# Both directions' decay rates of a gated delta rule computed together, between the first head's convolutions, with that head's projection ahead of them

## The chip, the cores and the metric

The kernel runs on one core of one Trainium2 chip. The metric is device time in microseconds (us) of that core for one execution. TensorE multiplies matrices, VectorE, ScalarE and GpSimd work on tiles in SBUF and PSUM, and SyncE issues most of the transfers. In the profile they are PE (PEld is its weight load), DVE, ACT, POOL and SP.

## The reference, cut to what matters

The program computes two blocks one after the other. The first is a two-layer attention and recurrence model over 528 tokens. The second takes its 512 tokens and 256 tokens of context through a bidirectional gated delta rule with 8 heads of 128, and then through a Fourier branch and a feed-forward part. The change touches only the rates of the delta rule:

```
beta = sigmoid(p[..., OFF_B:OFF_A]).reshape(b, t, N_DIR, DN_HEADS)
a = p[..., OFF_A:OFF_G].reshape(b, t, N_DIR, DN_HEADS)
g = -exp(a_log) * softplus(a + dt_bias)
...
qkv = silu(dwconv1d(p[..., OFF_Q:OFF_Z], conv_qkv))
q = l2norm(q) * DN_HEAD_DIM ** -0.5 ; k = l2norm(k)
...
gc = cumsum(chunks(g))          # within each chunk
rhs = [v * beta, k * (beta * exp(gc))] ; k_tail = k * exp(g_last - gc) ; q_head = q * exp(gc)
```

For each of 768 tokens, 2 directions and 8 heads there are four numbers: `beta`, the running sum of the log decay inside a chunk of 128 tokens (`cum`; the backward direction sums from the other end), the exponential of what is left to the chunk's end (`tails`), and `-beta * exp(cum)`.

## The kernel before, in words

Each engine has one program, written as Python functions that issue its instructions in order, with semaphore waits between engines. An engine never passes a waiting instruction. The first layers, which end at 3086 us of the span, are not touched.

The second block's input is `hT`, 1024 features by 768 tokens. The function `rates_tensor` multiplies it by the piece `ab`, a weight matrix whose 128 columns hold the `beta` and `a` features of both directions in four groups of 8, each at a multiple of 32. The result has 128 rows in two PSUM banks. Then, for one direction after the other, `rates_scalar` and `rates_vector` pass tiles of 8 rows by 768 back and forth: a sigmoid; the softplus as max(g, 0) + ln(1 + exp(-|g|)); the scan; and two exponentials. The constant `restart` makes the scan begin anew in every chunk. `rates_tensor` transposes the four results into one PSUM bank (`columns`), token by token, and VectorE copies them to `column`. Direction 1 begins once direction 0's transposes are done, which the semaphore `columns_turned` marks. The tiles `log_decay`, `softplus_work`, `tail_rows` and `restart` lie on memory that the raw head tiles use next. Therefore `delta_tensor`, `delta_vector` and `delta_scalar` begin only after all rates are done (`k.ends("rates")`), and TensorE also waits until `columns` is copied.

`delta_turns` lists the units of work in one order for all engines, and each engine issues its part of each unit. For head 0 it is: `project` for q, k and v (f32 multiplications of `hT` by three pieces of weights; the copies out of PSUM to `head_raw` go to ScalarE, VectorE, ScalarE), and then `clear` (GpSimd), three `conv` (VectorE multiplies and adds three taps, ScalarE applies SiLU), `square` and `unit` (the lengths of q and k), `tokens`, `open` and `gram` for each direction, and `eliminate`. q has 512 tokens, k and v have 768. From then on the two directions of head h alternate with the preparation of head h + 1. The rates are first read in `open` (`cum` and `beta` as rows, `column` as numbers for each token).

PSUM banks are handed out in a ring of eight (`k.turn("main", range(8))`), and `k.open` waits until the last user of a bank has been read. The weights come on SP's queue through three slots, so that a piece is loaded when the piece three before it has been multiplied. ScalarE loads a table (`ACT_TABLE_LOAD`) where the next function isn't in the one that is loaded.

In the profile all VectorE, ScalarE, TensorE and DMA instructions of these functions stand under the lines of small helpers: L202 matmul, L205 transpose, L208 activation, L211 tensor_tensor, L214 tensor_scalar, L217 scalar_tensor_tensor, L220 scan, L223 copy, L235 memset and L238 DMA.

Of the kernel before, what the change touches and what calls it, by code (L numbers as in the profile page):

```python
# [2373 lines left out]
def delta_layout(k, sp, s):  # L2374
# [6 lines left out]
    top = sp.top  # L2381
    s["log_decay"] = sp.take("log_decay", [32 + DN, T2])
    s["softplus"] = sp.take("softplus_work", [32 + DN, T2])
    s["tails"] = sp.take("tail_rows", [32 + DN, T2])
    s["restart"] = sp.take("restart", [32 + DN, T2])
    s["rate"] = sp.take("rate", [32 + DN, 1])
    sp.top = top
# [48 lines left out]

def rates_tensor(k, s):
# [15 lines left out]
    out = ("columns",)  # L2453
    for mark in k.open(out, k.turn("main", range(8))):
        pe.wait_ge(*mark)
    for d in range(2):
        part = rows_part(d)
        pe.wait_ge(*k.at("rates", d, "minus"))
        pe.wait_ge(*k.at("rates_act", d, "grown"))
        for kind, rows in ((BETA, s["beta"]), (TAIL, s["tails"]), (MINUS_BE, s["log_decay"]), (GC, s["cum"])):  # L2460
            for n in range(NCH):
                at = ((d * 4 + kind) * NCH + n) * DN
                ins = pe.transpose(k.view(out, P, at, at + DN), rows[part, n * P:(n + 1) * P], k.c["ident"][part, part])
        if d == 0:
            ins.then_inc(*k.up("columns_turned", 0))
    ins.then_inc(*k.filled(out))


def rates_source(k, n):
    i = k.index[("ab",), 0]  # L2470
    first = 512 * k.bank_of[("piece", i)]
    return k.psum[32 * n:32 * n + DN, first:first + T2]


def rates_scalar(k, s):
# [4 lines left out]
    key = ("piece", k.index[("ab",), 0])  # L2480
    ac.dma_start(s["restart"][:, :], k.t["k_restart"][0:32 + DN, :]).then_inc(*k.up("restart2_in", 0, step=16))
    ac.activation(s["rate"][:, :], c["a_log"][:, :], ACT.Exp).then_inc(*k.up("rates_act", "rate"))
    for d in range(2):
        part = rows_part(d)
        g, w, tail, cum, beta = (s[x][part, :] for x in ("log_decay", "softplus", "tails", "cum", "beta"))
        ac.wait_ge(*k.full(key))
        if d:
            ac.wait_ge(*k.at("columns_turned", 0))
        ac.activation(beta, rates_source(k, 2 * d), ACT.Sigmoid).then_inc(*k.up("rates_act", d, "beta"))
        ac.wait_ge(*k.at("rates", d, "least"))  # L2490
        ac.activation(w, w, ACT.Exp).then_inc(*k.up("rates_act"))
        ac.wait_ge(*k.now("rates_act"))
        ac.activation(w, w, ACT.Ln, bias=k.c["one"][part, :]).then_inc(*k.up("rates_act", d, "softplus"))
        ac.wait_ge(*k.at("rates", d, "tails"))
        ac.activation(tail, tail, ACT.Exp).then_inc(*k.up("rates_act"))
        ac.activation(g, cum, ACT.Exp).then_inc(*k.up("rates_act", d, "grown"))
    ahead_scalar(k, k.parts(("ab",)))
    k.leave("rates", "scalar")


def rates_vector(k, s):
# [4 lines left out]
    ve.tensor_copy(s["masks"][:, :, :], c["levels"][:, 2 * FIRST_LEVEL:2 * len(LEVELS), :]).then_inc(*k.up("masks", 0))  # L2506
    key = ("piece", k.index[("ab",), 0])
    ve.wait_ge(*k.at("restart2_in", 0))
    for d in range(2):
        part = rows_part(d)  # L2510
        g, w, tail, cum, beta = (s[x][part, :] for x in ("log_decay", "softplus", "tails", "cum", "beta"))
        if d:
            ve.wait_ge(*k.at("columns_turned", 0))
# [68 lines left out]
def delta_turns():  # L2582
    for x in range(3):
        yield ("project", 0, x)
# [1365 lines left out]
```

## Time and profile before

| what | value |
| --- | --- |
| time, median of 3 runs | 4782.89 us (4776.24 to 4792.09) |
| the profiled execution: its own time | 4803.96 us |
| the profiled execution: span | 4802.5 us |
| mean granted TensorE clock | 0.864 of full |
| PE busy | 3996.3 us (83%) |
| DVE, ACT, POOL busy | 1402.6, 1366.9, 1287.6 us |

The span runs from the first to the last instruction, and the execution's own time is 1.46 us longer. The profiled execution was 21.07 us above the median of the timed runs. The granted clock is 1.0 at 2.4 GHz and 0.5 at 1.2 GHz, and a value between is a mix of the two over the stretch.

### The profile page before, as it was taken

Reading aid. Unit: us, or ns where it says so; the run is one execution under the profiler, and the core shown is the slowest. Engines: PE = TensorE matmul, PEld = TensorE weight load, DVE = VectorE, ACT = ScalarE, POOL = GpSimd, SP = SyncE. Lnnn points to the kernel's source line nnn. Section 1 sums busy time; section 2 is a strip of 40 time slices with the busy share of each in tenths; the row PEclk is TensorE's granted clock in tenths of the full one; section 3 lists DMA queues with packets and bytes.
Section 4 is the critical chain, followed back from the end, with each engine's and each line's share of the span. In section 5 each row is a group of like instructions: output and inputs, shape, how many; then the busy total and the mean of one; then the engine's idle time right before and its main releaser. Section 6 shows DMA issues by size and latency. Waiting matters only on the chain. (4 is left out here: it accounts for less than half of the span.)

```text
span 4802.5 us, 53063 instructions
## 1 busy us (share of the span) xinstructions
PE 3996.3 (83%) x22050; PEld 3264.4 (68%) x22050; DVE 1402.6 (29%) x2428; ACT 1366.9 (28%) x2297; POOL 1287.6 (27%) x1170
## 2 busy tenths in 40 slices
PE   5689879778998879879769998379899979796998
PEld 4477668768986667768759971147776765575776
DVE  1343234430001143235520000323333331124541
ACT  3223332333222222332332210322432331223222
POOL 3101021144543211022245540011123220333553
PEclk9778779888998877789889999678889979998999
DMA  5011111242222211111232226201000001231322
GB/s 174 22 36 38 34 56 52 65 138 67 89 84 79 67 33 40 40 60 54 86 112 89 93 91 211 75 17 32 18 19 20 24 13 58 79 97 48 92 92 75
DMA packets 141772, 320.37 MB, mean 67 GB/s; under 512 B 47833, under 2 KB 59481, under 8 KB 141273
## 3 DMA queue, kind: packets, MB, share of 16 engines
q1 hardware_dynamic: 122160, 278.72, 18.8%
q10 hardware_dynamic: 19372, 38.25, 2.3%
q8 instruction: 175, 2.87, 0.2%
q14 instruction: 65, 0.53, 0.0%
HBM read 287.71 MB, written 33.52 MB: 67 GB/s over the span
## 5 line engine op out<-in xcount | busy, mean ns | idle before, releaser
L211 POOL TENSOR_TENSOR weights_lo<-weights,weights_hi 128x1024 fp32r<-128x1024 f32 (+1 forms) x422 | 905.6, 2147 | 2287.1 <-ACT weights_hi L208 2287.1
L202 PE MATMUL psum<-uT_hi,weights_hi 128*128 128x264 f32 (+1 forms) x2816 | 874.7, 311 | 47.2 <-issue 20.0
L202 PE MATMUL psum<-uT_hi,weights_lo 128*128 128x264 f32 (+1 forms) x2816 | 856.2, 304 | 0.0
L202 PE MATMUL psum<-uT_lo,weights_hi 128*128 128x264 f32 (+1 forms) x2816 | 850.8, 302 | 0.0
L208 ACT ACTIVATE weights_hi<-weights 128x1024 fp32r<-128x1024 f32 (+1 forms) x422 | 404.4, 959 | 1072.3 <-PE psum L202 769.1
L202 PEld LDWEIGHTS psum<-uT_hi,weights_hi 128*128 128x128 f32 x2816 | 593.2, 211 | 84.1 <-issue 53.0
L202 PEld LDWEIGHTS psum<-uT_hi,weights_lo 128*128 128x128 f32 x2816 | 593.7, 211 | 0.0
L202 PEld LDWEIGHTS psum<-uT_lo,weights_hi 128*128 128x128 f32 x2816 | 592.3, 210 | 0.0
L202 PE MATMUL psum<-hT,weights 128*128 128x512 f32 (+1 forms) x736 | 267.8, 523 | 7.0 <-DVE hT L211 6.0
L202 PE MATMUL psum<-weights_hi,middle_hi 128*128 128x512 f32 (+1 forms) x572 | 227.2, 397 | 11.2 <-POOL middle_lo L211 11.2
L202 PE MATMUL psum<-weights_hi,middle_lo 128*128 128x512 f32 (+1 forms) x572 | 226.7, 396 | 0.0
L202 PE MATMUL psum<-weights_lo,middle_hi 128*128 128x512 f32 (+1 forms) x572 | 226.3, 396 | 0.0
L202 PEld LDWEIGHTS psum<-hT,weights 128*128 128x128 f32 x736 | 140.9, 194 | 125.0 <-issue 117.4
L202 PE MATMUL psum<-weights_hi,uT_hi 128*128 128x512 f32 (+3 forms) x384 | 145.6, 379 | 67.1 <-POOL uT_lo L211 35.5
L208 ACT ACT_TABLE_LOAD x120 | 154.0, 1283 | 107.6 <-PE psum L202 61.3
L211 DVE TENSOR_TENSOR middle_work<-middle_work,psum 128x528 f32<-128x528 f32 (+1 forms) x44 | 30.6, 696 | 489.3 <-PE psum L202 489.3
L202 PE MATMUL psum<-u2T_hi,weights_hi 128*128 128x512 f32 x352 | 140.7, 400 | 14.6 <-POOL weights_lo L211 7.5
L202 PE MATMUL psum<-qkT 32*128 32x512 f32 (+8 forms) x432 | 140.4, 459 | 6.2 <-issue 2.0
L202 PE MATMUL psum<-weights_hi,uT_lo 128*128 128x512 f32 (+3 forms) x384 | 145.2, 378 | 0.0
L202 PE MATMUL psum<-weights_lo,uT_hi 128*128 128x512 f32 (+3 forms) x384 | 144.3, 376 | 0.0
L214 POOL TENSOR_SCALAR delta_r_k<-head_ktok,column 128x128 f32<-128x128 f32 x96 | 56.0, 605 | 318.3 <-PE psum L202 318.3
L202 PE MATMUL psum<-u2T_lo,weights_hi 128*128 128x512 f32 x352 | 139.1, 395 | 0.0
(420 smaller groups left out, 6801.5 us busy)
## 6 DMA issues: line engine op xcount, KB each, us to landing
weights<-in_stream SPq DMA_DIRECT2D x443, 512.0 KB, 3.6
scratch_gate<-yT SPq DMA_DIRECT2D x32, 264.0 KB, 2.2
gate<-scratch_gate SPq DMA_DIRECT2D x32, 264.0 KB, 3.5
scratch_h<-h ACTq DMA_DIRECT2D x16, 512.0 KB, 5.2
weights<-in_stream SPq DMA_DIRECT2D x64, 128.0 KB, 3.0
scratch_gate<-yT SPq DMA_DIRECT2D x32, 256.0 KB, 2.1
gate<-scratch_gate SPq DMA_DIRECT2D x32, 256.0 KB, 3.5
h<-scratch_h ACTq DMA_DIRECT2D x12, 512.0 KB, 5.0
```

Of the source, the lines that this page charges most:

```text
L202: return self.engine.matmul(*a, **k) if self.engine else SILENT
L208: return self.engine.activation(*a, **k) if self.engine else SILENT
L211: return self.engine.tensor_tensor(*a, **k) if self.engine else SILENT
L214: return self.engine.tensor_scalar(*a, **k) if self.engine else SILENT
```

## The change

The three projections of head 0 now come right after `ab` on every engine. All that `rates_scalar` keeps is the load of `restart` and the exponential of `a_log`, and `rates_vector` keeps the copy of the masks. The rest is cut in five steps, `rate` 0 to 4, and `first_units` sets them into the order of head 0: steps 0 and 1 after the projections, step 2 after the first convolution, step 3 after the second, step 4 after the third. Each instruction now handles rows 0 to 39, where direction 0 has rows 0 to 7, direction 1 has rows 32 to 39, and the rows between hold nothing that is used. Only the two instructions that turn the sum round for the backward direction stay 8 rows high. For this the columns of `ab` are ordered beta, beta, a, a. The transposes put 40 columns each into two banks, `("columns", 0)` and `("columns", 1)`. The work tiles move to memory that `delta_grown` and its neighbours use later. GpSimd clears head 0's tiles after the inputs and no longer after the rates.

```diff
@@ delta_layout
-    top = sp.top
-    s["log_decay"] = sp.take("log_decay", [32 + DN, T2])
...
     sp.top, sp.end = rest
+    top = sp.top
+    for name in ("log_decay", "softplus", "tails", "restart"):
+        s[name] = sp.take(f"rates_{name}", [32 + DN, T2])
+    s["rate"] = sp.take("rate", [32 + DN, 1])
+    sp.top = top
+BOTH = slice(0, 32 + DN)
+def rate_scalar(k, s, h, step):
+    ac, c = k.ac, k.c
+    g, w, tail, cum, beta = (s[x][BOTH, :] for x in ("log_decay", "softplus", "tails", "cum", "beta"))
+    if step == 0:
+        ac.wait_ge(*k.full(("piece", k.index[("ab",), 0])))
+        ac.activation(beta, rates_source(k, 0), ACT.Sigmoid).then_inc(*k.up("rates_act", "beta"))
+    if step == 1:
+        ac.wait_ge(*k.at("rates", "least"))
+        ac.activation(w, w, ACT.Exp).then_inc(*k.up("rates_act"))
+        ac.wait_ge(*k.now("rates_act"))
+        ac.activation(w, w, ACT.Ln, bias=c["one"][BOTH, :]).then_inc(*k.up("rates_act", "softplus"))
+    if step == 2:
+        ac.wait_ge(*k.at("rates", "tails"))
+        ac.activation(g, cum, ACT.Exp).then_inc(*k.up("rates_act", "grown"))
+        ac.activation(tail, tail, ACT.Exp).then_inc(*k.up("rates_act", "tails"))
+def rate_vector(k, s, h, step):
...
+    if step == 0:
+        ve.wait_ge(*k.at("rates_act", "beta"))
+        ve.tensor_scalar(g, rates_source(k, 64), c["dt_bias"][BOTH, :], None, ALU.add).then_inc(*k.read(key))
...
+    if step == 2:
...
+        ve.wait_ge(*k.at("rates_act", "softplus"))
+        ve.tensor_tensor(g, g, w, ALU.add).then_inc(*k.up("rates"))
...
+        back = s["cum"][rows_part(BACKWARD), :]
+        ve.tensor_tensor(back, s["log_decay"][rows_part(BACKWARD), :], back, ALU.subtract).then_inc(*k.up("rates"))
...
+        ve.tensor_tensor(chunked(tail), spread(total, 2, P), chunked(cum), ALU.subtract).then_inc(*k.up("rates", "tails"))
+    if step == 3:
+        ve.wait_ge(*k.at("rates_act", "grown"))
+        ve.scalar_tensor_tensor(out=g, in0=g, scalar=-1.0, in1=beta, op0=ALU.mult, op1=ALU.mult).then_inc(*k.up("rates", "minus"))
+    for x in range(2) if step == 4 else ():
+        out = ("columns", x)
...
+        for d in range(2):
+            ins = ve.tensor_copy(s["column"][:, d, 2 * x:2 * x + 2, :, :], view[:, :, :, rows_part(d)])
+def rate_tensor(k, s, h, step):
...
+    pe.wait_ge(*k.at("rates", "minus"))
+    pe.wait_ge(*k.at("rates_act", "tails"))
...
+                ins = pe.transpose(k.view(out, P, at, at + 32 + DN), rows[BOTH, n * P:(n + 1) * P], k.c["ident"][BOTH, BOTH])
+def first_units():
+    return [[("project", 0, x)] for x in range(3)] + [
+        [("clear", 0, 0), ("clear", 0, 1), ("rate", 0, 0), ("rate", 0, 1)], [("conv", 0, 0)], [("rate", 0, 2)], [("conv", 0, 1)],
+        [("rate", 0, 3)], [("conv", 0, 2)], [("rate", 0, 4)]]
@@ delta_turns
-    for x in range(3):
-        yield ("project", 0, x)
+    yield from (x for unit in first_units() for x in unit)
@@ delta_tensor (delta_vector, delta_scalar alike)
-    for mark in k.ends("rates"):
-        k.pe.wait_ge(*mark)
-    k.pe.wait_ge(*k.emptied(("columns",)))
@@ second_matrix
-        for n, at in enumerate((OFF_B, OFF_A, OFF_B + DN, OFF_A + DN)):
+        for n, at in enumerate((OFF_B, OFF_B + DN, OFF_A, OFF_A + DN)):
```

On TensorE the order before, from the multiplications by `ab` (the first two rows) to the first squares of head 0, was this:

```order
L202 MATMUL psum<-hT,weights 128x512 x8
L202 MATMUL psum<-hT,weights 128x256 x8
L205 MATMUL psum<-ident,beta 128x8 x6
L205 MATMUL psum<-ident,tail_rows 128x8 x6
...
L205 MATMUL psum<-ident,cum 128x8 x6
L202 MATMUL psum<-hT,weights 128x512 x16
L202 MATMUL psum<-hT,weights 128x256 x8
L202 MATMUL psum<-hT,weights 128x512 x8
L202 MATMUL psum<-hT,weights 128x256 x8
L202 MATMUL psum<-head_square,ones 128x512 x2
```

On TensorE from the end of the multiplications of head 0 (the first row) it is now:

```order
L202 MATMUL psum<-hT,weights 128x256 x8
L205 MATMUL psum<-ident,beta 128x40 x6
L205 MATMUL psum<-ident,rates_tails 128x40 x6
L205 MATMUL psum<-ident,rates_log_decay 128x40 x6
L205 MATMUL psum<-ident,cum 128x40 x6
L202 MATMUL psum<-head_square,ones 128x512 x2
```

The transposes of the rates moved from ahead of head 0's projection to behind it, and there are 24 of 40 columns where there were 48 of 8.

On VectorE the order now, from the copy of k's projection (`head_raw`) to the copies of the columns, is this:

```order
L223 COPY head_raw<-psum 128x768
L214 TENSOR_SCALAR rates_log_decay<-psum,dt_bias 40x768
L214 TENSOR_SCALAR rates_softplus<-rates_log_decay 40x768
L211 TENSOR_TENSOR rates_softplus<-rates_softplus,rates_log_decay 40x768
L214 TENSOR_SCALAR head_conv_q<-head_raw_q,conv_qkv 128x512
...
L214 TENSOR_SCALAR rates_log_decay<-rates_log_decay 40x768
L211 TENSOR_TENSOR rates_log_decay<-rates_log_decay,rates_softplus 40x768
...
L211 TENSOR_TENSOR rates_tails<-rates_softplus,cum 40x768
L214 TENSOR_SCALAR head_conv<-head_raw,conv_qkv 128x768
...
L217 SCALAR_TENSOR_TENSOR rates_log_decay<-rates_log_decay,beta 40x768
L214 TENSOR_SCALAR head_conv<-head_raw,conv_qkv 128x768
...
L223 COPY column<-psum 128x96 x4
```

Before, the 22 instructions of the rates and one copy of `column` stood ahead of `head_raw`; now 12 stand behind it between the convolutions, with four copies of columns after the last one.

On ScalarE the order now, from the exponential of `a_log` to the first square, is this:

```order
L208 ACTIVATE rate<-a_log 40x1
L208 ACTIVATE head_raw_q<-psum 128x512
L208 ACTIVATE head_raw<-psum 128x768
L208 ACT_TABLE_LOAD
L208 ACTIVATE beta<-psum 40x768
L208 ACT_TABLE_LOAD
L208 ACTIVATE rates_softplus<-rates_softplus 40x768
L208 ACT_TABLE_LOAD
L208 ACTIVATE rates_softplus<-rates_softplus,one 40x768
L208 ACT_TABLE_LOAD
L208 ACTIVATE head_conv_q<-head_conv_q 128x512
L208 ACT_TABLE_LOAD
...
```

The sigmoid that begins the rates stood ahead of both copies of the projections, and now stands behind the second one, `head_raw` of v.

## Rows read from the trace of the kernel before

**Rows 1.** The core's span and mean granted TensorE clock.

```profile
core 0: 4802.5 us, clock 0.864
```

**Rows 2.** Stretches: length, each engine's busy time (instructions), PEclk, DMA share, GB/s.

```profile
3086.00:3098.13 12.13, 12.03 (x32) 6.63 (x32) 0.56 (x1) 1.49 (x2) 0.00 (x0) 0.87 0.03 10
3098.13:3135.11 36.98, 5.42 (x49) 5.26 (x49) 19.29 (x23) 17.29 (x17) 0.00 (x0) 0.56 0.05 14
3135.11:3165.42 30.31, 30.31 (x80) 16.05 (x80) 0.96 (x1) 0.60 (x1) 1.41 (x2) 0.92 0.10 35
...
3300.00:3400.00 100.00, 92.31 (x493) 72.07 (x492) 40.64 (x79) 34.70 (x67) 23.41 (x74) 0.88 0.08 22
...
3500.00:3600.00 100.00, 92.57 (x468) 73.65 (x467) 35.35 (x72) 32.87 (x61) 23.41 (x74) 0.82 0.08 21
...
3800.00:3900.00 100.00, 91.17 (x527) 74.64 (x525) 40.86 (x88) 35.45 (x70) 25.05 (x82) 0.90 0.05 11
```

**Rows 3.** Waits from 3086 to 3200 us: in total, times, longest.

```profile
PE psum L205 <- DVE log_decay L217: 30.9, 2, 16.4
```

**Rows 4.** Timeline, 3086 to 3136 us: start, length, instruction [idle before <- releaser].

```profile
3086.10 12.03 PE L202 MATMUL psum<-hT,weights 128*128 128x512 f32 x32 [5.96 <-DVE hT L211]
...
3098.16 46.99 SPq L238 DMA_DIRECT2D weights<-in_stream  x2
3098.16 0.80 ACT L208 ACTIVATE beta<-psum 8x768 f32<-8x768 f32 x1 [10.22 <-PE psum L202]
...
3101.67 0.84 ACT L208 ACTIVATE softplus_work<-softplus_work 8x768 f32<-8x768 f32 x1 [1.41 <-DVE softplus_work L211]
3102.53 1.28 ACT L208 ACT_TABLE_LOAD   x1
3103.82 0.93 ACT L208 ACTIVATE softplus_work<-softplus_work,one 8x768 f32<-8x768 f32 x1
...
3111.56 0.95 DVE L217 SCALAR_TENSOR_TENSOR log_decay<-log_decay,beta 8x768 f32<-8x768 f32 x1 [1.64 <-ACT log_decay L208]
...
3112.61 0.78 PE L205 MATMUL psum<-ident,beta 8*128 8x8 f32 x6 [14.48 <-DVE log_decay L217]
...
3122.58 0.95 DVE L211 TENSOR_TENSOR log_decay<-log_decay,softplus_work 8x768 f32<-8x768 f32 x1
...
3128.14 0.95 DVE L211 TENSOR_TENSOR tail_rows<-softplus_work,cum 8x768 f32<-8x768 f32 x1
...
3134.50 0.56 DVE L223 COPY column<-psum 128x384 f32<-128x384 f32 x1 [2.82 <-PE psum L205]
...
3135.11 15.26 PE L202 MATMUL psum<-hT,weights 128*128 128x512 f32 x29 [0.65 <-DVE column L223]
```

**Rows 5.** Timeline, 3136 to 3193 us: head 0's copies, convolutions, squares and first transposes.

```profile
3144.90 0.60 ACT L208 ACTIVATE head_raw_q<-psum 128x512 f32<-128x512 f32 x1 [14.20 <-PE psum L202]
...
3155.21 0.96 DVE L223 COPY head_raw<-psum 128x768 f32<-128x768 f32 x1 [20.16 <-PE psum L202]
...
3165.46 0.81 ACT L208 ACTIVATE head_raw<-psum 128x768 f32<-128x768 f32 x1 [19.96 <-PE psum L202]
...
3166.41 0.49 DVE L214 TENSOR_SCALAR head_conv_q<-head_raw_q,conv_qkv 128x512 f32<-128x512 f32 x1 [10.24 <-ACT head_raw L208]
...
3168.38 0.61 DVE L214 TENSOR_SCALAR head_conv<-head_raw,conv_qkv 128x768 f32<-128x768 f32 x1
...
3171.53 0.61 DVE L214 TENSOR_SCALAR head_conv<-head_raw,conv_qkv 128x768 f32<-128x768 f32 x1
...
3174.79 0.84 ACT L208 ACTIVATE head_conv<-head_conv 128x768 f32<-128x768 f32 x1 [2.30 <-DVE head_conv L217]
...
3176.43 2.04 PE L202 MATMUL psum<-head_square,ones 128*128 128x512 f32 x2 [11.01 <-ACT head_square L208]
...
3189.97 2.79 PE L205 MATMUL psum<-ident,head_conv 128*128 128x128 f32 x12 [4.19 <-issue]
```

**Rows 6.** DMA issues of the whole span: count, KB each, median us to landing.

```profile
weights<-in_stream SPq DMA_DIRECT2D x443, 512.0 KB, 3.6
```

More of the change, by code:

```diff
@@ L2452, in rates_tensor, with rates_source @@
     k.user_of[i] = key
[L2453 to L2472, printed above, removed]
+def rates_source(k, first):
+    at = 512 * k.bank_of[("piece", k.index[("ab",), 0])]
+    return k.psum[first:first + 32 + DN, at:at + T2]
 def rates_scalar(k, s):
@@ L2479, in rates_scalar @@
     ac.wait_ge(*k.at("h_stored", "x"))
-    key = ("piece", k.index[("ab",), 0])
-    ac.dma_start(s["restart"][:, :], k.t["k_restart"][0:32 + DN, :]).then_inc(*k.up("restart2_in", 0, step=16))
+    ac.dma_start(s["restart"][:, :], k.t["k_restart"][BOTH, :]).then_inc(*k.up("restart2_in", 0, step=16))
     ac.activation(s["rate"][:, :], c["a_log"][:, :], ACT.Exp).then_inc(*k.up("rates_act", "rate"))
[L2483 to L2496, printed above, removed]
     ahead_scalar(k, k.parts(("ab",)))
-    k.leave("rates", "scalar")
 def rates_vector(k, s):
@@ L2540, in rates_vector @@
-        ve.scalar_tensor_tensor(out=g, in0=g, scalar=-1.0, in1=beta, op0=ALU.mult, op1=ALU.mult).then_inc(
-            *k.up("rates", d, "minus"))
-    out = ("columns",)
-    ve.wait_ge(*k.full(out))
-    ve.tensor_copy(s["column"][:, :, :, :, :].rearrange("p d k n h -> p (d k n h)"),
-                   k.view(out, P, 0, 8 * NCH * DN)).then_inc(*k.read(out))
-    k.leave("rates", "vector")
+        back = s["cum"][rows_part(BACKWARD), :]
+        ve.tensor_tensor(back, s["log_decay"][rows_part(BACKWARD), :], back, ALU.subtract).then_inc(*k.up("rates"))
@@ new lines, in rate_vector @@
+    for x in range(2) if step == 4 else ():
+        out = ("columns", x)
+        view = k.view(out, P, 0, 2 * NCH * (32 + DN)).rearrange("p (k n h) -> p k n h", k=2, n=NCH)
+        ve.wait_ge(*k.full(out))
+        for d in range(2):
+            ins = ve.tensor_copy(s["column"][:, d, 2 * x:2 * x + 2, :, :], view[:, :, :, rows_part(d)])
+        ins.then_inc(*k.read(out))
+def rate_tensor(k, s, h, step):
+    if step != 4:
+        return
+    pe = k.pe
+    pe.wait_ge(*k.at("rates", "minus"))
+    pe.wait_ge(*k.at("rates_act", "tails"))
+    for x, kinds in enumerate(((s["beta"], s["tails"]), (s["log_decay"], s["cum"]))):
+        out = ("columns", x)
+        for mark in k.open(out, k.turn("main", range(8))):
+            pe.wait_ge(*mark)
+        for kind, rows in enumerate(kinds):
+            for n in range(NCH):
+                at = (kind * NCH + n) * (32 + DN)
+                ins = pe.transpose(k.view(out, P, at, at + 32 + DN), rows[BOTH, n * P:(n + 1) * P], k.c["ident"][BOTH, BOTH])
+        ins.then_inc(*k.filled(out))
@@ L2747, in open_tensor @@
         pe.wait_ge(*mark)
+    if h == 0:
+        for x in range(2):
+            pe.wait_ge(*k.emptied(("columns", x)))
     part = rows_part(d)
@@ L2827, in clear_scattered_pool @@
     po, b = k.po, set_of(s, h, d)
-    for mark in k.ends(("direction", h - 2, d)) if h >= 2 else k.ends("rates"):
+    for mark in k.ends(("direction", h - 2, d)) if h >= 2 else k.ends("inputs"):
         po.wait_ge(*mark)
@@ L3145, in delta_vector @@
 def delta_vector(k, s):
-    for mark in k.ends("rates"):
-        k.ve.wait_ge(*mark)
-    steps = {"project": project_vector, "conv": conv_vector, "unit": unit_vector, "tokens": tokens_head_vector, "open": open_vector,
+    steps = {"rate": rate_vector, "project": project_vector, "conv": conv_vector, "unit": unit_vector, "tokens": tokens_head_vector, "open": open_vector,
              "gram": gram_vector, "flip": flip_vector, "block": block_vector, "grow": grow_vector, "solve": solve_vector, "pass_on": pass_on_vector}
```

49 lines of the change are left out of this document (17 added, 32 removed).

## The prediction

> **What bounds the kernel now.** Four views are enough, read from the widest to the narrowest. The core's row [rows 1] gives the span, 4802.5 us, and says that the TensorE clock is at neither end. The table of stretches [rows 2] then shows what is special about the place of the change. TensorE multiplies by `ab` until 3098.13 and head 0's projections begin at 3135.11. In the 36.98 us between, TensorE is busy for 5.42 us, VectorE for 19.29 us and ScalarE for 17.29 us. No engine is full, so this is a chain of small instructions that hand work to each other. In the head loops (the stretches at 3300, 3500 and 3800) TensorE is busy for 91 to 93 us of each 100. The waits [rows 3] name the hole: TensorE stood 30.9 us in two waits for VectorE's last instruction of each direction's rates.
>
> The timeline [rows 4] shows the chain itself. The sigmoid starts at 3098.16 as `ab` ends; direction 0's transposes start at 3112.61; direction 1 repeats it all; the copy of the columns is at 3134.50; and TensorE's projections start at 3135.11, released by that copy. Yet those projections read only `hT` and weights. So the hole is a matter of order. The second timeline [rows 5] goes on: the copies of q, k and v at 3144.90, 3155.21 and 3165.46, the convolutions on VectorE one behind the other, the last SiLU at 3174.79 and the squares on TensorE at 3176.43. From the projections' end to the squares TensorE has nothing. That gap lies on the path as well, and there the rates are put now.
>
> **What the change removes.** Head 0's projections follow `ab` at once. I time their end by ScalarE's copy of v, which starts as they end. Between the copies of k and v and of q and k lie 10.25 and 10.31 us [rows 5]. These stretches hold 768 columns and run at full clock. That of q has 512 columns, so it is worth 2/3 of 10.28, or 6.85 us. It took 9.79 us, from 3135.11 [rows 4] to 3144.90 [rows 5], because TensorE came out of the hole at half clock (0.92 over the whole stretch, 0.56 in the hole before [rows 2]). After the change there is no hole: TensorE has been busy for 12.03 us when q begins. So the copy of v starts at 3098.17 + 6.85 + 10.31 + 10.25 = 3125.58, which is 39.9 us earlier than 3165.46. Of that, 37.0 is the hole and 2.9 is the clock.
>
> Do the weights arrive in time? The piece for v is issued at 3098.16 [rows 4], when `ab`'s slot is free, and takes 3.6 us to land [rows 6]. It is needed at 3115.3, so 13 us are spare. The pieces for q and k lie ahead of it on the queue. Every later piece is released by a multiplication that is itself earlier. The PSUM ring keeps its order: two transposed banks replace one, and every later tile has the same predecessor in its bank as before, from head 0's second length on (the `beta` rows apart, whose predecessors are long read). GpSimd's two clears move ahead and nobody waits for them there.
>
> **What the change adds.** ScalarE does not pass a waiting instruction. The new sigmoid stands behind the copy of v, so nothing of the rates runs beside the projections. All of it comes after, within the first convolutions. I count from the start of that copy, with slots (start to next start) from the rows. An instruction of 40 rows costs what one of 8 does, since the elements per row set it: the 8-row SiLU-sized activation took 0.84 us, and the 128-row one at 3174.79 took 0.84 as well [rows 4, 5].
>
> - copy of v 0.81, table load 1.28 and two gaps: the sigmoid starts at 2.13;
> - sigmoid, bias, negation and minimum, to the exponential: 3101.67 − 3098.16 = 3.51, so 5.64, where VectorE is free for the first convolution;
> - the exponential and the next table load: 3103.82 − 3101.67 = 2.15, then the logarithm 0.93, which ends at 8.72. VectorE's first convolution has a slot of 1.97 (3166.41 to 3168.38), is done at 7.6, then takes the maximum (under 0.95) and waits until 8.76;
> - from the addition to `tails`, the two backward instructions included: 3128.14 − 3122.58 = 5.56, so 14.32; `tails` itself 0.98, so 15.30;
> - second convolution 3.15 (3168.38 to 3171.53): 18.45. The exponentials (two of 0.84) and their table loads run beside it on ScalarE. The product with beta takes a slot of 0.98: 19.43;
> - third convolution to its SiLU: 3174.79 − 3171.53 = 3.26, so 22.69.
>
> Before, that SiLU started 3174.79 − 3165.46 = 9.33 us after the copy of v. So the change adds 13.4 us there.
>
> The transposes can start at 19.5 and the squares at 22.69 + 1.64 = 24.3 (3174.79 to 3176.43). No row shows a 40-column transpose. At the 8-column price (0.78 for 6) the 24 take 3.1 us; at the 128-column price (2.79 for 12) they take 5.6. That ends at 22.6 or 25.1, so they cost nothing or 0.8 us. I take nothing, since 40 columns are nearer to 8 than to 128. The four copies of columns cost 0.56 each at most, that of the 384-column one. They run while TensorE and ScalarE work on q's length, which VectorE waits for. If the transposes were late they would hold the squares directly, and the copies next.
>
> **The sum.** 39.9 − 13.4 = 26.5 us less. From the squares on, everything moves forward by this: TensorE is at half clock there before and after, each unit is released by the one before it, and SP's transfers of head 0 start from VectorE's `lt`, which moves too. Against the profiled execution's own 4803.96 us this is 4777.5. That execution lies 21.07 us above the median of the runs; the saving is a fixed number of microseconds, so I take the same off the median: 4782.89 − 26.5 = 4756.4 us, which is the forecast. The terms alone bound the saving from 22.7 (no clock gained, 2.9; late transposes, 0.8) to 27.5 (a microsecond of small gaps).
>
> **A rule weighed against a row.** The exponential at 3101.67 lasts 0.84 us, the load starts at 3102.53 and the logarithm at 3103.82 [rows 4]. So a switch of function holds ScalarE for 1.31 us. Two loads come onto the path, ahead of the sigmoid and of the logarithm. If each held the engine as long again, the saving would be 26.5 − 2.6 = 23.9 us.
>
> The Trainium skill, "ScalarE: Activation LUTs", What ACT_TABLE_LOAD costs, has every switch of set cost a drain of about 1.38 us besides the load's 1.28, about 2.66 in all. By it an estimate of the saving is 26.5 − 2.8 = 23.7. The row has half of this, and I go by the row.
>
> **The rivals.**
>
> - **The loads at twice the price**, as just worked out: 4759 us. The pair of rows above speaks against it. Chance 0.05.
> - **The rates are hidden after all**, so that the last SiLU keeps its distance from the copy of v: 39.9 less, 4743 us. It would need ScalarE to take the sigmoid during the projections, or VectorE to have room. VectorE's three convolutions had slots of 1.97, 3.15 and 3.15 and follow each other, so any instruction between them adds its length. Chance 0.03.
> - **The change is swallowed by another chain**, for example because head 0's `open` or SP's queue was waiting for something that does not move. In the waits I find nothing of this kind: TensorE, VectorE and ScalarE wait for each other only. It would give 4783 us. Chance 0.04.
> - **Slower, through the clock in the head loops.** TensorE has 91 to 93 us of work in each 100 there, and its granted clock was 0.88, 0.82 and 0.90 in three such stretches [rows 2]. It falls in pauses, and the pauses of 700 us now meet another phase. If all seven stretches ran at 0.82 in place of 0.88, they would take 700 × (0.88/0.82 − 1) = 51 us more, and the time would be 4808 us. It decides once the mean clock of the loops is 3.8% lower (26.5 of 700), about 0.88 to 0.85. Against it: the three timed runs are 15.85 us apart in all, so this clock averages out from run to run, and the change doesn't touch a loop. Chance 0.10 that it takes over 12 us and 0.03 that it takes over 41.
>
> **How the numbers follow.** About 0.3%, 14.3 us, is what a measurement of this kernel can tell from no change. The forecast has a chance of 0.78, and the loads 0.05; both are faster by more than that. With 0.03 for the hidden rates this makes 0.86 faster. Same takes the swallowed change, 0.04, and the clock's middle part, 0.07: 0.11. Slower has 0.03. The range takes the bounds of the terms (4755 to 4760), and on either side half of the spread of the runs, 8 us, and some of the clock's case on the slow side: 4743 to 4772. The hidden rates are its lower end.
>
> **What the profile would show.** TensorE without a gap from `ab` into 80 multiplications at full clock, ending near 3125.5; ScalarE's copy of v there; the sigmoid 2.1 us behind it; the last SiLU 22.7 us behind it; transposes done before the squares; the squares near 3150; all later stages with their old lengths. It would be wrong if 40-row instructions were dearer than 8-row ones, if the projections had to wait for a weight, or if the loops' clock moved by several hundredths.

## The result and the profile after

The changed kernel took 4773.01 us (median of 22 runs, 4752.95 to 4786.95) against 4789.79 us of the kernel before (22 runs, 4774.98 to 4812.06). The ratio is 0.9965 with a 95% interval of 0.9951 to 0.9978, so it is 16.8 us faster. In two later comparisons, each on one chip, it was 25.8 us faster (0.9948, 0.9928 to 0.9968) and 16.9 us faster (0.9966, 0.9951 to 0.9981). The forecast was 26.5 us less, 4756.4 us, with a range up to 4772, so the time lies 1.0 us above the range. The range had been laid round a median of three runs of the kernel before, which 22 runs put 6.9 us higher. The rest of the miss, 9.7 us, is in the saving.

The profiled execution has a span of 4772.8 us, 29.7 us less than before; 5.6 us of this lie ahead of the change. These are its stretches at the place of the change: `ab` with the projections, then from the copy of v to the first squares, then the head loops up to the Fourier part, then the rest. The columns are those of [rows 2], which has the same place before.

```profile
3080.53:3121.60 41.07, 41.06 (x112) 22.25 (x112) 1.45 (x2) 0.80 (x2) 1.83 (x2) 0.93 0.14 42
3121.60:3145.76 24.16, 2.78 (x24) 2.67 (x25) 18.81 (x29) 15.73 (x17) 0.00 (x0) 0.55 0.07 22
3145.76:3974.76 829.00, 727.32 (x3744) 567.77 (x3744) 287.45 (x576) 269.62 (x511) 184.95 (x590) 0.84 0.08 23
3974.76:4772.80 798.04, 683.87 (x2768) 519.52 (x2768) 251.95 (x324) 207.15 (x273) 292.22 (x140) 0.94 0.25 77
```

The 112 rows of multiplications run without a gap. (A multiplication in f32 stands as two rows in these traces: the 56 in the orders above are 112 here.) From the first by `ab` to the squares it is now 65.23 us, and it was 90.33 (3086.10 to 3176.43 in [rows 4, 5]). The waits of the changed kernel, to be held against [rows 3], have one of 19.4 us, the old two of 30.9 being gone:

```profile
PE psum L205 <- DVE rates_log_decay L217: 19.4, 1, 19.4
...
DVE rates_log_decay L214 <- ACT beta L208: 12.3, 1, 12.3
```

The timeline of the changed kernel from the copy of v answers to [rows 5]:

```profile
3121.63 0.81 ACT L208 ACTIVATE head_raw<-psum 128x768 f32<-128x768 f32 x1 [20.04 <-PE psum L202]
3122.45 1.28 ACT L208 ACT_TABLE_LOAD   x1
3123.75 0.80 ACT L208 ACTIVATE beta<-psum 40x768 f32<-40x768 f32 x1
...
3127.21 0.84 ACT L208 ACTIVATE rates_softplus<-rates_softplus 40x768 f32<-40x768 f32 x1 [1.36 <-DVE rates_softplus L211]
...
3128.07 1.28 ACT L208 ACT_TABLE_LOAD   x1
...
3129.37 0.93 ACT L208 ACTIVATE rates_softplus<-rates_softplus,one 40x768 f32<-40x768 f32 x1
...
3130.41 0.95 DVE L211 TENSOR_TENSOR rates_log_decay<-rates_log_decay,rates_softplus 40x768 f32<-40x768 f32 x1 [0.80 <-ACT rates_softplus L208]
...
3139.99 0.94 DVE L217 SCALAR_TENSOR_TENSOR rates_log_decay<-rates_log_decay,beta 40x768 f32<-40x768 f32 x1
...
3140.99 0.86 PE L205 MATMUL psum<-ident,beta 40*128 40x40 f32 x6 [19.40 <-DVE rates_log_decay L217]
...
3142.94 0.84 PE L205 MATMUL psum<-ident,cum 40*128 40x40 f32 x6
...
3144.11 0.75 DVE L223 COPY column<-psum 128x96 f32<-128x96 f32 x4
3144.11 0.84 ACT L208 ACTIVATE head_conv<-head_conv 128x768 f32<-128x768 f32 x1 [3.16 <-DVE head_conv L217]
...
3145.76 2.05 PE L202 MATMUL psum<-head_square,ones 128*128 128x512 f32 x2 [1.99 <-ACT head_square L208]
```

The sigmoid starts 2.12 us behind the copy of v (forecast 2.13), the last SiLU 22.48 us (22.69) and the squares 24.13 us (24.3). The four groups of transposes start about 0.65 us apart, where those of 8 columns started 0.64 us apart before, and are done 2 us ahead of the squares; the copies of the columns take 0.75 us.

### The profile page after: what moved, and what is told of

Same layout as the page of the kernel before. It is cut to its first block and busy times, and to the rows that moved or that the text cites. A ratio compares the mean times of both kernels' runs of the same rounds, so it can differ in the third digit from the quotient of the medians.

```text
span 4772.8 us, 52999 instructions
## 1 busy us (share of the span) xinstructions
PE 3985.6 (84%) x22026; PEld 3253.7 (68%) x22026; DVE 1392.5 (29%) x2421; ACT 1358.5 (28%) x2289; POOL 1286.0 (27%) x1170
```

## The experiments

Eighteen more profiles were taken, fourteen of them with times against the kernel before on the same chip; e8, e15, e16 and e18 are one execution each. This table collects them. "Place" is from the first multiplication by `ab` to the first squares, "gap" from the copy of v to the squares, "loops" from the squares to the first multiplication of the Fourier part, and "busy" how long TensorE was busy in the loops, all from the one profile.

| kernel | median less that of before, us | ratio (95%) | place | gap | loops | busy |
| --- | --- | --- | --- | --- | --- | --- |
| before | | | 90.3 | 11.0 | 828.0 | 729.3 |
| before, e2 | −4.7 | 0.9993 (0.9979 to 1.0007) | 90.8 | 11.0 | 824.7 | 720.5 |
| before, e15 | | | 90.3 | 11.0 | 823.4 | 721.5 |
| before, e18 | | | 91.5 | 11.0 | 825.3 | 726.7 |
| changed | −16.8 | 0.9965 (0.9951 to 0.9978) | 65.2 | 24.1 | 829.0 | 727.3 |
| changed, e1 | −25.8 | 0.9948 (0.9928 to 0.9968) | 63.6 | 24.1 | 830.9 | 729.5 |
| changed, e8 | | | 64.2 | 24.1 | 838.2 | 741.1 |
| changed, e16 | | | 63.7 | 24.1 | 841.0 | 740.2 |
| changed, e17 | −16.9 | 0.9966 (0.9951 to 0.9981) | 64.1 | 24.1 | 831.3 | 733.7 |
| e3 merged only | −9.1 | 0.9983 (0.9969 to 0.9998) | 71.4 | 11.0 | 830.3 | 731.7 |
| e5 two chains | −13.9 | 0.9971 (0.9961 to 0.9981) | 72.9 | 32.5 | 820.0 | 718.5 |
| e6 one block | −15.1 | 0.9966 (0.9950 to 0.9983) | 66.7 | 27.1 | 841.7 | 743.8 |
| e4 beside the projection | −33.9 | 0.9927 (0.9906 to 0.9947) | 51.7 | 11.0 | 848.8 | 751.3 |
| the same, e9 | −28.2 | 0.9937 (0.9913 to 0.9962) | 51.4 | 11.0 | 838.2 | 741.1 |
| e7 before, longer hole | +13.3 | 1.0036 (1.0019 to 1.0053) | 102.1 | 11.0 | 824.5 | 723.5 |
| e10 before, gap + 2.9 | +8.5 | 1.0019 (0.9999 to 1.0040) | 94.2 | 13.9 | 815.3 | 711.3 |
| e11 before, gap + 5.9 | +5.3 | 1.0015 (0.9992 to 1.0038) | 97.0 | 16.9 | 811.8 | 706.3 |
| e12 changed, gap + 2.9 asked for | −19.8 | 0.9967 (0.9948 to 0.9987) | 66.0 | 26.3 | 835.5 | 733.6 |
| e13 before, filled wait | +3.3 | 1.0000 (0.9982 to 1.0018) | 91.7 | 11.0 | 818.4 | 734.9 |
| e14 changed, filled wait | −12.7 | 0.9966 (0.9943 to 0.9990) | 65.1 | 24.1 | 829.0 | 744.9 |

**The two kernels again.** No edit; e1, e8, e16 and e17 are the changed kernel, e2, e15 and e18 the kernel before.

> The changed kernel once more, for a second profile and more times. Theory A (the shift carries in full, and the 17 us of the first comparison are the 25 us of this place less chance in the clock of all other stages): the time from the first multiplication by ab to the first squares of head 0 is 65 us again (it was 90.3 in the kernel before), give or take 2 for the clock at its start, and the time is 20 to 28 us below the kernel before. Theory B (part of the shift is given back later, a third of it): the same 65 us at this place, but head loops that take some 8 us longer than in the kernel before, and a time 14 to 20 us below.

> The kernel before against itself, as a null and for a second profile of its stages. Both theories: ratio 1 within its interval, 90 us from the first multiplication by ab to the first squares. The head loops, from the first squares of head 0 to the first multiplication after them, give by how much a stage that nobody touched differs from one execution to the next: theory A expects 5 to 10 us, theory B under 3.

The place is the same in every profile of a kernel within 2 us. In the mean it is 90.7 us before and 64.2 after, so 26.5 us are saved there, as the sum had it. The parts ahead and behind do not tell the two kernels apart: `ab` begins at 3077.8 us in the mean of the four profiles before (3071.4 to 3086.1) and at 3076.9 in the five after (3073.8 to 3080.5), and the rest behind the loops took 797.8 to 799.8 us in the profiles of both. e1 did not decide between its theories: the median lies with A, the loops with B. The loops of the kernel before differed by 3.3 us in e2, where A had said 5 to 10 and B under 3.

**One half alone: merged, but ahead of the projections (e3).**

```diff
 def first_units():
+    return [[("clear", 0, 0), ("clear", 0, 1)]] + [[("rate", 0, step)] for step in range(5)] + [
+        [("project", 0, x)] for x in range(3)] + [[("conv", 0, x)] for x in range(3)]
```

> One half of the change alone: both directions in one instruction of 40 rows, but the whole chain stays ahead of head 0's projections, which wait for its transposes. The chain then is 3.5 + 3.1 + 5.6 + 1.0 + 0.8 (or 1.6) + 1.0 us and 24 transposes of 3.4 us, some 19 us in place of 37. Theory A: 18 us faster than the kernel before, about 0.38%. Theory B (a third given back): 12 us. If 40 rows were dearer than 8, the sigmoid, the scan and the others would last longer than 0.80 and 1.75 us.

The place is 19.3 us shorter than in the mean of the kernel before, where 18 were expected. The kernel is 9.1 us faster, and its interval (1 to 15 us) leaves out the 18 of theory A. Merging is worth more locally than moving the merged chain (another 7.2 us).

**The other half alone: moved, but two chains (e5).** Each step is issued for rows 0 to 7 and again for rows 32 to 39.

```diff
-        [("clear", 0, 0), ("clear", 0, 1), ("rate", 0, 0), ("rate", 0, 1)], [("conv", 0, 0)], [("rate", 0, 2)], [("conv", 0, 1)],
-        [("rate", 0, 3)], [("conv", 0, 2)], [("rate", 0, 4)]]
+        [("clear", 0, 0), ("clear", 0, 1)] + both(0) + both(1), [("conv", 0, 0)], both(2), [("conv", 0, 1)],
+        both(3), [("conv", 0, 2)], [("rate", 0, 4)]]
```

> The changed kernel with the merging undone: the same places among the convolutions, but two instructions of 8 rows for each of 40. This adds on VectorE 1.04 + 0.58 + 0.98 at the first place, 0.58 + 0.98 + 0.64 + 1.78 + 0.19 + 0.98 at the second (the backward pair is there in both) and 0.98 at the third, 8.7 us in all, and hides the waits of about 0.9 us for ScalarE. If three convolutions and the rates simply queue on VectorE, the copy of v to the first squares takes 32 to 33 us in place of 24.1, and the kernel is 8 us slower than the changed one and 14 to 18 us faster than the kernel before. Rival (the waits between the two engines are the cost, not VectorE's instructions): under 28 us at this place.

The gap is 32.5 us, 8.4 more than 24.1. So each VectorE instruction between the convolutions adds its length, and 40 rows cost what 8 do: this kernel's scan of 8 rows and the changed kernel's of 40 both took 1.75 us. The place is 72.9 us, so the move alone is worth 17.8 us, merging alone 19.3 and both together 26.5: the two halves take in part the same time away.

**Not interleaved (e6).** Steps 0 to 3 in one block ahead of the three convolutions.

> The changed kernel with the interleaving undone: the merged rates in one block behind the projections and ahead of all three convolutions. VectorE then waits for ScalarE's exponential and logarithm (3.1 us, of which the first convolution's 2.0 no longer fill a part) and for the exponential of the sum (0.9). Copy of v to the first squares: 24.1 + 3.1 = 27.2 us; 3 us slower than the changed kernel, 22 us faster than the kernel before. If the interleaving carried the gain, it would be over 10 us slower than the changed kernel.

The gap is 27.1 us, 3.0 more, as expected. The median is 15.1 us below the kernel before, where 22 were expected; the interval (8 to 24 us) holds both. The interleaving itself is worth 3 us at the place; the gain is in the order of the projections and in merging.

**A better place (e4 and e9).**

```diff
+    return [[("rate", 0, step)] for step in range(4)] + [[("project", 0, x)] for x in range(3)] + [
+        [("clear", 0, 0), ("clear", 0, 1)], [("conv", 0, 0)], [("conv", 0, 1)], [("conv", 0, 2)], [("rate", 0, 4)]]
```

> The merged rates on VectorE and ScalarE directly behind ab, in their order ahead of the copies of head 0's projections, so that they run while TensorE multiplies; TensorE transposes them after the third convolution as in the changed kernel. The chain of some 16 us ends before the projections do (27.4 us). Theory A: the last SiLU comes 9.3 us behind the copy of v as in the kernel before, so 13.4 us less than the changed kernel, and 36 to 40 us less than the kernel before (0.8%). Theory B: two thirds of it, 24 to 27 us. A rival for both: the late copies of q and k, or the rates' transposes, hold something up, and it is no faster than the changed kernel.

The timeline of e4, from the sigmoid to the copies of the projections:

```profile
3073.88 0.80 ACT L208 ACTIVATE beta<-psum 40x768 f32<-40x768 f32 x1 [11.40 <-PE psum L202]
...
3087.97 0.95 DVE L217 SCALAR_TENSOR_TENSOR rates_log_decay<-rates_log_decay,beta 40x768 f32<-40x768 f32 x1 [0.91 <-ACT rates_log_decay L208]
3088.58 0.57 ACT L208 ACTIVATE head_raw_q<-psum 128x512 f32<-128x512 f32 x1
3091.06 0.96 DVE L223 COPY head_raw<-psum 128x768 f32<-128x768 f32 x1 [2.14 <-PE psum L202]
3101.28 0.56 PE L205 MATMUL psum<-ident,beta 40*128 40x40 f32 x6
3101.38 0.81 ACT L208 ACTIVATE head_raw<-psum 128x768 f32<-128x768 f32 x1 [12.23 <-PE psum L202]
```

The whole chain of 15 us lies beside the projections, and the copy of q waits for it without holding anything. The place is 51.6 us, 12.6 us less than in the changed kernel. It is the fastest kernel here, by 33.9 and 28.2 us against the kernel before. In both of its profiles the head loops are long (848.8 and 838.2 us), but `ab` begins at 3060.6 and 3062.7 us, 14 to 17 us earlier than in the mean of the two kernels above. Why the untouched first part was so short in both is not known.

> The kernel with the rates beside the projection once more, for its time and a second profile. Its only profile had head loops of 848.8 us against 824.5 to 828.0 of the kernel before, and yet its median was 34 us lower, with 38.9 us less at the place itself. Theory C (the head loops' clock takes one of a few patterns, by chance in each execution): another length than 848.8, nearer 830, and a median 30 to 38 us below the kernel before. Theory D (the pattern belongs to the program, since it follows from how the work stands to the clock when the loops begin): again 845 to 850, and the median of the first comparison must have been a lucky one, so 15 to 25 us below.

The second profile has loops of 838.2 us and a median 28.2 us lower. Theory D missed with both numbers. Theory C had the other length right, but wanted it nearer 830 and the median at 30 to 38.

**Length added to the hole (e7).** 23 idle copies on VectorE ahead of the copy of the columns, in the kernel before.

> The kernel before with 23 more copies of the masks on VectorE ahead of the copy of the columns, which do nothing but make TensorE wait some 13.5 us longer (23 x 0.59) at the place that the change shortens. It asks how a length at this place turns into time of the whole. Theory A (a shift carries in full): 13.5 us slower, 0.28%. Theory B (the rest gives part of a shift back): 9 us. Theory C (the head loops fall into one of a few patterns of clock, each of them set anew in every execution, and worth more than what is asked for here): the place is 13.5 us longer in the trace, head loops anywhere from 820 to 850 us whatever the kernel, and the median 5 to 22 us slower.

The place grew by 11.4 us only, since the copies also filled VectorE's wait of 2.8 us for the transposes (3134.50 in [rows 4]). The median rose by 13.3 us (interval 9 to 25), and the loops of the one profile, 824.5 us, were like those of the kernel before.

**Where the saving goes.** Repeated profiles of the changed kernel:

> A third profile of the changed kernel, for the head loops alone. So far the lengths from the first squares to the Fourier part are 828.0 and 824.7 us in the kernel before and 829.0 and 830.9 in the changed one, and the single heads take 92, 96 or 102 us at clocks of 0.93, 0.86 to 0.89 and 0.82. Theory B or a pattern that belongs to the changed order: again 829 to 831, and the last stretch again 115.4 us long (109.8 and 110.1 before). Theory C: another sum of the same lengths of heads, from 820 to 850.

e8 missed the 829 to 831 of its first theory: the loops took 838.2 us, with a last stretch of 115.3, as that theory had it.

With all profiles together, those listed below included, the loops are 825.4 us in the mean of four of the kernel before, and 834.1 in the mean of five of the changed one; no value of one group lies within the other. If nine such lengths fell by chance, the changed kernel's five would be the longest in 1 of 126 cases. 26.5 − 8.7 = 17.8 us is what is left, and 16.8, 25.8 and 16.9 were measured; the interval of the 25.8 (15 to 35 us) holds 26.5 as well.

The work in the loops is the same, 3744 or 3745 rows of TensorE and 269.3 to 270.3 us of ScalarE. Yet TensorE was busy with it for 724.5 us in the mean before and 734.4 after, 9.9 us longer, while its idle time did not grow (100.9 and 99.7 us). So the loops do not wait more; the same multiplications run slower. What differs is the granted clock.

The medians, which rest on many executions, show a loss too. In each of the ten comparisons of a kernel with a shorter place, the median fell by 1 to 13 us less than the place did, 7.7 in the mean. The timed runs also list their mean granted clock. Where 25.8 us were saved it rose from 0.8665 (23 runs) to 0.8688 (6 runs), and where 16.9 were saved it stayed, 0.8687 (17 runs) and 0.8685 (12 runs). To take 26.5 us near half clock out of 4790 would raise it by 0.002, an estimate from these numbers. Single runs lie from 0.863 to 0.873, so this agrees with the profiles but does not prove them.

The loops of the kernel before, its last six stretches head by head (from one load of the unit matrix on SP's queue to the next):

```profile
3410.59:3506.93 96.34, 88.73 (x469) 69.83 (x468) 36.81 (x74) 33.79 (x64) 23.43 (x74) 0.86 0.08 22
3506.93:3609.01 102.08, 93.05 (x469) 74.05 (x468) 36.65 (x73) 34.75 (x65) 23.41 (x74) 0.82 0.08 21
3609.01:3704.99 95.98, 88.37 (x473) 69.32 (x472) 36.80 (x74) 33.79 (x64) 23.41 (x74) 0.89 0.08 22
3704.99:3796.58 91.59, 82.57 (x469) 64.25 (x468) 36.58 (x73) 34.53 (x65) 23.40 (x74) 0.93 0.08 23
3796.58:3894.61 98.03, 90.42 (x504) 72.44 (x502) 39.08 (x82) 34.34 (x66) 23.42 (x74) 0.90 0.05 11
3894.61:4004.40 109.79, 79.51 (x413) 60.77 (x413) 17.76 (x42) 19.13 (x50) 21.95 (x72) 0.80 0.15 48
```

And of the changed kernel in e16:

```profile
3372.66:3469.07 96.41, 88.81 (x470) 69.91 (x469) 36.78 (x74) 33.77 (x64) 23.31 (x74) 0.86 0.08 22
3469.07:3571.18 102.11, 93.09 (x469) 74.07 (x468) 36.63 (x73) 34.73 (x65) 23.31 (x74) 0.82 0.08 21
3571.18:3667.13 95.95, 88.35 (x473) 69.33 (x472) 36.77 (x74) 33.77 (x64) 23.31 (x74) 0.89 0.09 22
3667.13:3769.15 102.02, 93.01 (x469) 74.05 (x468) 36.62 (x73) 34.72 (x65) 23.32 (x74) 0.82 0.08 21
3769.15:3865.13 95.98, 88.38 (x487) 70.47 (x485) 38.05 (x78) 34.04 (x65) 23.31 (x74) 0.89 0.05 12
3865.13:3980.40 115.27, 87.38 (x429) 68.52 (x428) 18.88 (x46) 19.39 (x51) 21.86 (x72) 0.76 0.15 46
```

Most heads in these nine profiles take nearly 91.6, 96 or 102 us, with the clock at 0.93, at 0.86 to 0.89 or at 0.82 (some lie between, at 94.5 or 98), and length times clock hardly moves (85.2, 85.4 and 83.7 us for 0.93, 0.89 and 0.82). In the last stretch, all five profiles of the changed kernel have 115.3 to 115.5 us at 0.76, and all four of the kernel before 109.2 to 110.1 at 0.80 or 0.81. That is 5.7 of the 8.7 us; in the heads ahead of it the two kernels overlap. In the last stretch the traces show the difference instruction by instruction. The kernel before, TensorE in the last head:

```profile
3924.86 1.51 PE L205 MATMUL psum<-ident,delta_tt 128*128 128x128 f32 x6 [2.25 <-DMA delta_tt<-scratch_inverse]
3926.16 5.22 PE L202 MATMUL psum<-delta_t,delta_lt 128*128 128x64 f32 x24
...
3936.30 2.77 PE L205 MATMUL psum<-ident,delta_t 128*128 128x128 f32 x12
3938.86 2.85 PE L202 MATMUL psum<-delta_t,delta_lt 128*128 128x64 f32 x24
```

The changed kernel at the same place:

```profile
3889.70 1.51 PE L205 MATMUL psum<-ident,delta_tt 128*128 128x128 f32 x6 [2.26 <-DMA delta_tt<-scratch_inverse]
3891.01 5.22 PE L202 MATMUL psum<-delta_t,delta_lt 128*128 128x64 f32 x24
...
3901.14 2.77 PE L205 MATMUL psum<-ident,delta_t 128*128 128x128 f32 x12
3903.70 5.22 PE L202 MATMUL psum<-delta_t,delta_lt 128*128 128x64 f32 x24
...
3913.84 2.54 PE L205 MATMUL psum<-ident,delta_t 128*128 128x128 f32 x12
3916.21 2.79 PE L202 MATMUL psum<-delta_t,delta_lt 128*128 128x64 f32 x24
```

TensorE has been busy without a gap from the first row in both. In the kernel before the clock had risen to full when the second set of 24 began, 14 us later; in the changed kernel that set still ran at half, 5.22 against 2.85 us, and the first at full clock began at 3916.21, 26.5 us after the first row. These 12.5 us more at half clock cost about 6 us, an estimate that accounts for the whole 5.5 between the two stretches. Granted clock and busy time of two stretches of 15 us from the first row say the same, before:

```profile
3924.86:3939.86 15.00, 15.00 (x75) 15.00 (x76) 3.18 (x5) 1.57 (x2) 0.00 (x0) 0.53 0.19 68
3939.86:3954.86 15.00, 14.96 (x131) 14.28 (x131) 4.73 (x10) 3.74 (x6) 0.38 (x1) 1.00 0.00 1
```

and after:

```profile
3889.70:3904.70 15.00, 15.00 (x72) 15.00 (x72) 3.18 (x5) 1.56 (x2) 0.00 (x0) 0.50 0.18 68
3904.70:3919.70 15.00, 15.00 (x88) 15.00 (x88) 3.33 (x6) 1.68 (x3) 0.00 (x0) 0.62 0.00 0
```

> One more profile of the changed kernel, for its head loops (829.0, 830.9, 838.2). Theory D: over 828 again with a last stretch of 115.3 to 115.5. Theory C: anything from 812 to 849.

> One more profile of the kernel before, for its head loops (828.0, 824.7, and 824.5 with the longer hole). Theory D (the loops of the kernel before meet the clock in a favourable way that nearly every edit ahead of them spoils): 824 to 828 again, last stretch 109.8 to 110.1. Theory C (by chance in each execution): anything from 812 to 849.

> A fourth profile of the kernel before, for its head loops. Theory D: 823 to 828. Theory C: anywhere from 812 to 849.

> The changed kernel for its time on another chip and a fifth profile. So far 26.2 us are saved at the place of the change, and the head loops took 823.4 to 828.0 us in three profiles of the kernel before and 829.0, 830.9, 838.2 and 841.0 in the changed one, 9.4 us more in the mean. Theory D (the loops of the changed kernel run longer at half clock): loops of 829 to 841 again and a median 14 to 20 us below the kernel before. Theory C (chance): loops anywhere from 812 to 849, and medians that scatter round 26 us below.

The loops took 841.0, 823.4, 825.3 and 831.3 us, and the median of e17 was 16.9 us lower. This is as the theory that ties the pattern to the program has it, but for e15, which lies 0.6 us below its 824 to 828. Theory C allowed every one of these lengths; against it speaks only that the two groups stay apart.

**Moving the loops against the clock (e10, e11, e12).** Five or ten idle copies on VectorE ahead of head 0's first convolution.

```diff
+    for n in range(5 if (h, x) == (0, 0) else 0):
+        ve.tensor_copy(s["masks"][:, :, :], k.c["levels"][:, 2 * FIRST_LEVEL:2 * len(LEVELS), :]).then_inc(*k.up("masks"))
+        ve.wait_ge(*k.now("masks"))
```

> The kernel before with five idle copies on VectorE (2.9 us) ahead of head 0's first convolution, which is behind the last rise of the clock and ahead of the head loops. The 13.5 us of e7 lay ahead of that rise, and its head loops were those of the kernel before (824.5). Theory A: 2.9 us slower, loops 824 to 828. Theory D: the loops meet the clock 2.9 us later, so they take another pattern, 830 to 850 us; the median is 6 to 20 us slower (or as much faster), not 3. Theory C: anything from 820 to 850 in one profile, and a median 3 us slower.

> The same with ten idle copies, 5.9 us. Theory A: 5.9 us slower, loops 824 to 828. Theory D: a third pattern, or that of the kernel before again; the difference of the medians is not 5.9 us by more than its interval in this kernel or in the one with five copies. Theory C: a median 6 us slower.

> The changed kernel with the same five idle copies, 2.9 us, ahead of head 0's first convolution. Its own loops took 829.0, 830.9 and 838.2 us, the last stretch always 115.3 to 115.5. Theory A and C: 3 us slower than the changed kernel, 17 us faster than the kernel before. Theory D: another pattern; if it is that of the kernel with two chains (820.0, with 8.4 us between), the added idle time makes it no slower than the changed kernel.

Idle time of 2.9 and 5.9 us took the profiled loops out of 823 to 828 us, to 815.3 and 811.8: net, less time in the profile for more waiting. Theory D had said 830 to 850 for e10, and missed. The medians rose by 8.5 and 5.3 us, with intervals that hold 2.9 and 5.9, as theory A has it. One profile is therefore not the mean of a kernel's loops, and chance has a part in them too; e5, with loops of 820.0 us and yet a saving of only 13.9, says the same. The changed kernel with the gap (which grew by 2.2 us) was 19.8 us faster than before, which tells nothing apart.

**Filling the last head's wait (e13, e14).**

```diff
+    for n in range(21 if (h, d) == (DN - 1, 0) else 0):
+        pe.matmul(k.view(key, P, 0, 512), k.c["ones"][:, :], s["hT"][:, n % KD, 0:512], start=True, stop=True)
```

> The kernel before with 21 multiplications of ones by hT (18 us at full clock) in the 20 us in which TensorE waits for the last head's inverse; their result is overwritten by the transposes that follow. In the traces the clock is at half after that wait for 14 us of work in the kernel before and for 23 us in the changed one, and the last stretch is 110 and 115.4 us long. If the clock falls for want of work in that wait, it stays up now: last stretch 102 to 104 us, 6 to 8 us less, and the whole as much faster. If it falls anyway, 110 us again.

> The same filling in the changed kernel. If what the last stretch lost (5.4 us against the kernel before) is the later rise of the clock, it is now 102 to 104 us as well: 11 to 13 us less than in the changed kernel, and the whole 8 to 12 us faster than it. If the last stretch stays 5 us longer than in e13, its cause is another than the clock.

Both expectations of a gain missed. In e14 TensorE is at full clock through the filled wait and at half a few us later, though it paused for only 1.76 and 2.97 us:

```profile
3859.42 18.19 PE L202 MATMUL psum<-hT,ones 128*128 128x512 f32 x42
3879.37 0.88 PE L205 MATMUL psum<-ident,delta_tt 128*128 128x128 f32 x6 [1.76 <-DMA delta_tt<-scratch_inverse]
3883.22 1.51 PE L205 MATMUL psum<-ident,delta_tt 128*128 128x128 f32 x6 [2.97 <-DMA delta_tt<-scratch_inverse]
3884.52 5.22 PE L202 MATMUL psum<-delta_t,delta_lt 128*128 128x64 f32 x24
```

The granted clock, third number from the end, is full in the filling, mixed over the pauses and at half behind them:

```profile
3859.42:3877.60 18.18, 18.18 (x44) 7.80 (x42) 0.29 (x1) 5.00 (x18) 11.34 (x45) 1.00 0.04 7
3877.60:3884.52 6.92, 2.19 (x13) 1.97 (x13) 0.96 (x1) 2.12 (x8) 0.00 (x0) 0.85 0.30 66
3884.52:3907.35 22.83, 22.83 (x110) 22.83 (x109) 4.85 (x8) 1.62 (x2) 0.00 (x0) 0.50 0.07 30
```

The last stretch stayed at 115.3 us, and in e13 it was 115.8 in place of 110, with the same 22.8 us at half clock. The filling did not take the half clock away, so these two runs could not price it. But the two kernels now have the same last stretch, and e10, whose last stretch has the kernel before's own instructions, has 115.9 as well. So the 110 us belong to the kernel before as it stands, not to its code in that stretch.

## Why the prediction was wrong

Point by point, by its own steps:

- *The hole is a matter of order, and the copy of v comes 39.9 us earlier.* Right. From the first `ab` row to it the profiles show 79.4 us before and 41.1, 39.5, 40.1, 39.5 and 40.0 after, 38.3 to 39.9 less.
- *The change adds 13.4 us up to the last SiLU.* Right within 0.3: 22.48 − 9.33 = 13.15 us. e5 and e6 show the parts: instructions on VectorE add up, 40 rows cost as 8, and the interleaving with the convolutions hides 3.0 us of the waits for ScalarE.
- *Transposes and copies are hidden.* Right; the transposes go at the 8-column pace.
- *A switch of function holds ScalarE for 1.31 us.* Right. The logarithm starts 1.30 us after the load's start at 3128.07. By the Trainium skill, "ScalarE: Activation LUTs", What ACT_TABLE_LOAD costs, a drain of 1.38 us would come on top, and the trace has none here.
- *From the squares on, everything moves forward by this.* This step failed. The sum at the place was 26.5 us as forecast, but the head loops behind it were 8.7 us longer in the mean of the profiles, because TensorE ran the same multiplications at a lower granted clock (busy 9.9 us longer). The sum had no term for this. The prediction named the mechanism as a rival, with a chance of 0.10, but only from 12 us on and for loops of 700 us, which are 828 us long. A loss of 8.7 us was in no term and no rival; only the slow end of the range left some room for it. The ground for the small chance, that three runs only 15.85 us apart show a clock that averages out, says nothing of a difference between the two kernels, and the nine profiles show one.
- *4782.89 as the base.* This term was 6.9 us too low: three runs stood for the kernel before, and 22 runs had 4789.79. Against that base the range asked for a saving of 18 to 47 us, and 16.8 is below it. The same range laid round 4789.79, 4750 to 4779, would have held 4773.01. So about two fifths of the miss of 16.6 us are the base, and three fifths the smaller saving.

Why the clock is lower in the changed kernel's loops stays open. That the pattern is decided by how the loops stand to the clock when they begin is a conjecture. Two things speak for it: length added ahead of a rise of the clock (e7) left the loops at 824.5 us, and idle time behind it (e10, e11) moved them. Against it stand the medians of e10 and e11, and e3, e4 and e9, whose gap is that of the kernel before and whose loops took 830.3, 848.8 and 838.2 us. Over all twenty profiles another division fits better: the eight with the rates as before have loops of 811.8 to 828.0 us, whatever was added, and the twelve with merged or moved rates have 829.0 to 848.8, e5 with 820.0 apart. So it may be something that the edited kernels have in common, their places in PSUM or their order, and no run tests this. It stays open, too, how much of the 8.7 us a much longer series of profiles would leave.

## What to carry to other kernels

Put independent matrix work ahead of a serial chain of small instructions, let the chain run beside it on the other engines, and check which in-order copy the chain stands behind: here its place ahead of the copies was worth 12.6 us more than behind them. Merge instructions that differ only in partitions: here the same 768 elements a row cost 1.75 us in a scan and 0.84 us in an activation, with 8 rows or 40. A saving ahead of long stretches in which TensorE's clock moves between its levels need not be carried through one to one; here 26.5 us became 17 to 26. Take several profiles of both kernels, and compare the untouched stretches too. And take as many runs for the base of a forecast as its range is narrow: three runs missed by 6.9 us here.

## What was not expected of the hardware

The clock of TensorE left its mark on a loop nearly in steps: the same head took 91.6, 95.3 or 102.0 us in different executions. Eighteen microseconds of filling did not keep it up past pauses of 1.76 and 2.97 us and transposes between them. And 24 us of unbroken small multiplications and transposes (3889.70 to 3913.84) ran at half clock in the changed kernel's last head, where the same instructions were at full clock after 14 us in the kernel before.
